# A token-major accumulation for the experts' output and for project_out, and one-hot tiles built ahead of low parts

### What does this kernel compute?

```
x = layer_norm(DN_ALPHA * x + mixer(x) @ w_out, ...)
...
u = jnp.take(u_tab, expert, axis=0)                 # 16384 experts, 8 heads x 16 picks per token
h = jax.nn.gelu(jnp.einsum('thkd,td->thk', u, xb))
v = jnp.take(v_tab, expert, axis=0)
y = jnp.einsum('thk,thkd->td', gate * h, v)         # (tokens, 1024)
x = layer_norm(DN_ALPHA * x + y, ...)
```

### Which lines change?

1. `v_block` swaps the sides: the gated activations of a token tile are now stationary (128 tokens, or 64 of the sample), the v table moves, 512 columns at a time. A block is 18 matmuls of 512 columns in place of 24 of 256 and 24 of 64. Tokens come out on partitions. The sample tile's two halves go to partitions 0 to 63 and 64 to 127 of bank 4, that is to the two column halves of the array.
2. `project_out` writes its sample tile in the same way.
3. The two phases behind the experts (copies to y_T, 24 transposes) are gone. residual_norm takes the scale of y as an argument; for the sample tile it adds the two halves with two DVE instructions of 64x512 in place of one of 64x1024.
4. In DVE's loop the one-hots of the next group come ahead of low(n) and gated_low; the product of the present group stays behind them.

```diff
@@ project_out, tensor
                             for n in range(2):
-                                last = nc.tensor.matmul(ps[0:r, 2 * i + n, :], ss[:, k, t0:t0 + r],
+                                row, bank = (0, 2 * i + n) if i < 2 else (SAMPLE * n, 2 * i)
+                                last = nc.tensor.matmul(ps[row:row + r, bank, :], ss[:, k, t0:t0 + r],
...
@@ residual_norm, moments(i)
-                    link(nc.vector.scalar_tensor_tensor(out=x, in0=x, scalar=ALPHA * W_SCALE,
-                                                        in1=ps[0:r, 2 * i:2 * i + 2, :].rearrange("p a b -> p (a b)"),
-                                                        op0=ALU.mult, op1=ALU.add))
+                    if i < 2:
...
+                    else:
+                        for e in range(2):
+                            half = x[:, 512 * e:512 * e + 512]
+                            last = nc.vector.scalar_tensor_tensor(
+                                out=half, in0=half, scalar=ALPHA * y_scale,
+                                in1=ps[SAMPLE * e:SAMPLE * e + SAMPLE, 4, :], op0=ALU.mult, op1=ALU.add)
+                        link(last)
@@ peer
-        with ExitStack() as ctx:
-
-            y_T = sb("y_T", [128, KT, T], ctx=ctx)
-            with phase() as (block, s):
-                @block.scalar
...
-            with phase() as (block, s):
-                @block.tensor
-                def _(pe):
-                    for i, (t0, r) in enumerate(TILES):
-                        for f in range(KT):
-                            nc.tensor.transpose(ps[0:r, 2 * i + f // 4, 128 * (f % 4):128 * (f % 4) + 128],
-                                                y_T[:, f, t0:t0 + r], ident[:])
-        residual_norm(layer, 1)
+        residual_norm(layer, 1, V_SCALE * G_SCALE)
@@ peer_experts, tensor, v_block
-                    for f in range(KT):
-                        for m, (vv, ww) in enumerate(((b_hi, w_hi), (b_hi, w_lo), (b_lo, w_hi))):
-                            lhs, g = vv[:, p, f, :], k % RING
-                            nc.tensor.matmul(ps[:, f // 2, 256 * (f % 2):256 * (f % 2) + 256], lhs, ww[:, g, 0:PROMPT],
...
-                            last = nc.tensor.matmul(ps[:, 4, SAMPLE * f:SAMPLE * f + SAMPLE], lhs, ww[:, g, PROMPT:T],
...
+                    parts = ((w_hi, b_hi), (w_hi, b_lo), (w_lo, b_hi))
+                    for i, (t0, r) in enumerate(TILES):
+                        for m, (ww, vv) in enumerate(parts):
+                            for e in range(2):
+                                row, bank = (0, 2 * i + e) if i < 2 else (SAMPLE * e, 2 * i)
+                                last = nc.tensor.matmul(ps[row:row + r, bank, :], ww[:, g, t0:t0 + r],
+                                                        vv[:, p, 4 * e:4 * e + 4, :].rearrange("p k d -> p (k d)"),
+                                                        start=(begin and m == 0), stop=(end and m == 2))
@@ peer_experts, vector
                 for n in range(total):
+                    for j in after.get(n - RING, ()):
+                        if j + 1 < 2 * GROUPS:
+                            hots(j + 1)
                     if n >= RING and not by_pool(n):
                         low(n)
                     if n >= RING and order[n][0] == "v":
                         gated_low(v_order.index(order[n][1]))
                     for j in after.get(n - RING, ()):
-                        if j + 1 < 2 * GROUPS:
-                            hots(j + 1)
                         multiply(j)
```

More of the change, by code:

```diff
@@ L145, in build @@
     eps = sb("eps", [128, 1])
-    w_eps = sb("w_eps", [128, 1])
+    y_eps = sb("y_eps", [128, 2])
     x_spill = nc.dram_tensor("x_spill", [128, 3, D], F32, kind="Internal").ap()
@@ L197, in _ @@
             nc.vector.memset(eps[:], EPS)
-            nc.vector.memset(w_eps[:], EPS * W_SCALE ** 2)
+            nc.vector.memset(y_eps[:, 0:1], EPS * W_SCALE ** 2)
+            nc.vector.memset(y_eps[:, 1:2], EPS * (V_SCALE * G_SCALE) ** 2)
             nc.vector.memset(w_ones[:], W_SCALE)
@@ L377, in _, with residual_norm @@
                     last.then_inc(s.out, 1)
-    def residual_norm(layer, which, ahead=()):
+    def residual_norm(layer, which, y_scale, ahead=()):
         with ExitStack() as ctx, phase("loaded", "step", "var", "std", "rs", "norm", "gain", "ready0", "ready", "ahead",
@@ L412, in moments @@
                     x, r = rows[i], ROWS[i]
-                    link(nc.vector.scalar_tensor_tensor(out=x, in0=x, scalar=ALPHA * W_SCALE,
-                                                        in1=ps[0:r, 2 * i:2 * i + 2, :].rearrange("p a b -> p (a b)"),
-                                                        op0=ALU.mult, op1=ALU.add))
+                    if i < 2:
+                        link(nc.vector.scalar_tensor_tensor(
+                            out=x, in0=x, scalar=ALPHA * y_scale,
+                            in1=ps[0:r, 2 * i:2 * i + 2, :].rearrange("p a b -> p (a b)"),
+                            op0=ALU.mult, op1=ALU.add))
+                    else:
[5 more added lines that the diff above has]
+                        link(last)
                     nc.vector.bn_stats(out=st[0:r, i, 0, :], in_=x[:, 0:512])
@@ L466, in deviation @@
                     act.wait_ge(s.var, i + 1)
-                    nc.scalar.activation(sd[0:r, i:i + 1], mv[0:r, i, 1:2], ACT.Sqrt, bias=w_eps[0:r, :]
+                    nc.scalar.activation(sd[0:r, i:i + 1], mv[0:r, i, 1:2], ACT.Sqrt, bias=y_eps[0:r, which:which + 1]
                                          ).then_inc(s.std, 1)
@@ L1119, in peer @@
             raw = sb("raw", [128, RING, KT, 128], ctx=ctx)
-            residual_norm(layer, 0, [(raw[:, n], query_block(layer, n)) for n in range(RING)])
+            residual_norm(layer, 0, W_SCALE, [(raw[:, n], query_block(layer, n)) for n in range(RING)])
             peer_experts(layer, raw)
-        with ExitStack() as ctx:
-            y_T = sb("y_T", [128, KT, T], ctx=ctx)
-            with phase() as (block, s):
-                @block.scalar
[L1127 to L1132, removed]
-            with phase() as (block, s):
-                @block.tensor
-                def _(pe):
-                    for i, (t0, r) in enumerate(TILES):
-                        for f in range(KT):
-                            nc.tensor.transpose(ps[0:r, 2 * i + f // 4, 128 * (f % 4):128 * (f % 4) + 128],
-                                                y_T[:, f, t0:t0 + r], ident[:])
-        residual_norm(layer, 1)
+        residual_norm(layer, 1, V_SCALE * G_SCALE)
     def query_block(layer, n):
@@ L1406, in v_block @@
                     p, k = n % RING, v_order.index(order[n][1])
-                    begin, end = k == 0, k == NK - 1
+                    g, begin, end = k % RING, k == 0, k == NK - 1
                     pe.wait_ge(s.w_hi, k + 1)
                     pe.wait_ge(s.w_lo, k + 1)
-                    for f in range(KT):
-                        for m, (vv, ww) in enumerate(((b_hi, w_hi), (b_hi, w_lo), (b_lo, w_hi))):
-                            lhs, g = vv[:, p, f, :], k % RING
-                            nc.tensor.matmul(ps[:, f // 2, 256 * (f % 2):256 * (f % 2) + 256], lhs, ww[:, g, 0:PROMPT],
-                                             start=(begin and m == 0 and f % 2 == 0), stop=(end and m == 2),
-                                             skip_group_check=True)
-                            last = nc.tensor.matmul(ps[:, 4, SAMPLE * f:SAMPLE * f + SAMPLE], lhs, ww[:, g, PROMPT:T],
-                                                    start=(begin and m == 0 and f == 0), stop=(end and m == 2),
-                                                    skip_group_check=True)
+                    parts = ((w_hi, b_hi), (w_hi, b_lo), (w_lo, b_hi))
[6 more added lines that the diff above has]
+                                                        start=(begin and m == 0), stop=(end and m == 2))
                     last.then_inc(s.blk, 1)
```

### What does the profiler show before the change?

How to read it: one execution, slowest core, us unless ns; L and a number is a source line. 1 busy time by engine, 2 the same in 40 slices (tenths; PEclk the granted TensorE clock), 3 DMA queues, 4 the chain that set the end, 5 groups by cost and what they waited for, 6 DMA issues and landing times. The chain is left out here.

```text
span 5373.7 us, 112312 instructions
## 1 busy us (share of the span) xinstructions
PE 4835.5 (90%) x48284; PEld 3622.7 (67%) x48284; DVE 3300.4 (61%) x6417; ACT 2186.4 (41%) x3029; POOL 660.8 (12%) x311
## 2 busy tenths in 40 slices
PE   7799999989687999999975879999998789999997
PEld 4477688975323676788954347768897357768896
DVE  3595768553544776677445259576854359577844
ACT  2475333434102673333432047533343257533343
POOL 0262000000100550000000026200000036100000
PEclk8899999999788999999987589999999789999998
DMA  2444444435154444444440244444443244444443
GB/s 85 129 161 153 138 143 137 156 124 185 52 175 137 145 162 144 143 139 143 159 151 11 62 127 155 156 138 145 136 155 132 90 125 158 153 138 146 136 158 122
DMA packets 289633, 725.93 MB, mean 135 GB/s; under 512 B 26003, under 2 KB 103396, under 8 KB 288116
## 3 DMA queue, kind: packets, MB, share of 16 engines
q1 hardware_dynamic: 289142, 718.74, 40.8%
HBM read 687.98 MB, written 30.67 MB: 134 GB/s over the span
## 5 line engine op out<-in xcount | busy, mean ns | idle before, releaser
L1495 DVE SCALAR_TENSOR_TENSOR b_lo<-raw,b_hi 128x1024 f16<-128x1024 f32 x808 | 989.8, 1225 | 1006.5 <-ACT b_hi L1316 1006.2
L1399 PE MATMUL ps<-x_hi,b_hi 128*128 128x320 f16 x4608 | 1381.4, 300 | 18.4 <-DVE b_lo L1495 16.7
L1400 PE MATMUL ps<-x_lo,b_hi 128*128 128x320 f16 x4608 | 1381.2, 300 | 0.0
L1401 PE MATMUL ps<-x_hi,b_lo 128*128 128x320 f16 x4608 | 1381.0, 300 | 0.0
L1316 ACT ACTIVATE b_hi<-raw 128x1024 f16<-128x1024 f32 x808 | 851.1, 1054 | 1089.7 <-PE ps L1416 1084.5
L1413 PE MATMUL ps<-w_hi,b_lo 128*128 128x256 f16 x4096 | 1118.2, 273 | 0.0
L1413 PE MATMUL ps<-w_lo,b_hi 128*128 128x256 f16 x4096 | 1118.1, 273 | 0.0
L1413 PE MATMUL ps<-w_hi,b_hi 128*128 128x256 f16 x4096 | 1118.0, 273 | 0.0
L1416 PE MATMUL ps<-w_hi,b_lo 128*128 128x64 f16 x4096 | 789.3, 193 | 0.0
L1416 PE MATMUL ps<-w_lo,b_hi 128*128 128x64 f16 x4096 | 789.3, 193 | 0.0
L1416 PE MATMUL ps<-w_hi,b_hi 128*128 128x64 f16 x4096 | 789.1, 193 | 0.0
(11 more groups left out here) (222 smaller groups left out, 7066.9 us busy)
## 6 DMA issues: line engine op xcount, KB each, us to landing
raw<-in_peer_uT SPq DMA_DIRECT2D x512, 512.0 KB, 3.3
raw<-in_peer_v SPq DMA_DIRECT2D x512, 512.0 KB, 3.3
raw<-in_peer_w_q SPq DMA_DIRECT2D x64, 512.0 KB, 5.4
w_in<-in_ret_w_in SPq DMA_DIRECT2D x48, 512.0 KB, 5.6
w_in<-in_sgu_w_in SPq DMA_DIRECT2D x32, 512.0 KB, 7.8
s_in<-in_state_ret SPq DMA_DIRECT2D x32, 512.0 KB, 4.5
out<-s_new SPq DMA_DIRECT2D x32, 512.0 KB, 3.0
w_in<-in_gla_w_in SPq DMA_DIRECT2D x24, 512.0 KB, 7.9
```

The source lines that it names most:

```text
L1399: nc.tensor.matmul(dst, b_hi[:, p, k, :], x_hi[:, k, :], start=(k == 0), stop=False)
L1400: nc.tensor.matmul(dst, b_hi[:, p, k, :], x_lo[:, k, :], start=False, stop=False)
L1401: last = nc.tensor.matmul(dst, b_lo[:, p, k, :], x_hi[:, k, :], start=False, stop=(k == KT - 1))
L1495: nc.vector.scalar_tensor_tensor(out=b_lo[:, p].rearrange("p k e -> p (k e)"), in0=raw[:, p].rearrange("p k e -> p (k e)"), scalar=scale_o ...
```

### What were the times without the change?

| | us |
|---|---|
| median of 3 runs | 5374.69 (5374.49 to 5376.14) |
| the profiled execution | 5375.43 |
| its span, first to last instruction | 5373.7 |

### Did it help?

The kernel now needs 1.7% less time.

The changed kernel takes 5285.18 us (median of 4 runs, 5284.87 to 5285.65) against 5375.15 us before: ratio 0.9833, interval 0.9816 to 0.985, 90 us less. The forecast was 5297, range 5279 to 5341. The profiled execution's span went from 5373.7 to 5283.7 us.

What follows compares the result with a forecast made beforehand. PE's stream was taken to set the pace in plain blocks, with late one-hots making PE wait at scatters. Terms 82 - 25 - 32 + 1 - 104 = -78 from 5375.4 gave 5297 us, range 5279 to 5341.

Steps and rivals of the forecast that it cites:

- v blocks, 512: Plain v blocks on PE: 3.32 us each becomes 3.48 through form changes, +82 us over 512 blocks (+72 to +92).
- project_out, 40 k-steps: In project_out, a k-step goes from 4.11 to 3.48 us, -25 us over 40 k-steps (-24 to -26).
- phases behind the experts, with the norm's extra instruction: Behind the experts: copies and transposes gone, 4 x 7.95 = -32 us; the norm's extra DVE instruction, +1 us.
- one-hots: Scatter stretches: one-hots ahead of the low part end PE's wait at the scatter, -104 us (-82 to -106).
- my 94 for that loop: Follow-up forecast: with one-hots back behind low parts, late scatters lose 23.6 us a layer, 94 in all, giving 5379.
- The claim that nothing is late next: Scatter stretches: with one-hots 2.7 us early and DVE's round 3.83 under 3.96, PE sets the pace.
- The prediction's words on the tolls that "come on top": In the v block: as many columns pass (7680), and form-change tolls add to what 48 small matmuls' fixed costs were.
- the scores' dearer entry: In the scores, the first 64-form record is 324 ns against 273, so entry may cost 0.05 us rather than 0.03.
- The rival in which the halves share only in part: Sample-tile pairs: a pair costs more than one matmul; at 0.27 us a pair, 5390 us; chance 6%.
- the 0.22 that the prediction gave as its sign of being wrong: Sample-tile pairs on PE: starts more than 0.22 us apart would show the prediction wrong.
- strict order, by the estimate above: Follow-up theory for halves one after the other: matmuls start in program order, five slots for three, 221 us more, 5506.

Runs made afterwards that it cites:

- the loop put back: The changed kernel with the one-hots back behind the low parts, as in the loop of before: 5370.63 us, ratio 0.9995.
- The turned order: The changed kernel with token tiles in reverse order in every second v block and k-step, so neighbours' sample tiles meet: 5240.28 us, ratio 0.975.
- the scatter inside a block: The kernel with token tiles in turns, the scatter moved in front of the next v block's middle tile: 5222.54 us, ratio 0.9719.

### Why was the prediction right, term by term?

| term | predicted | measured | from |
|---|---|---|---|
| v blocks, 512 | +82 | +74 | 3.464 - 3.320 each |
| project_out, 40 k-steps | -25 | -26 | 4.109 to 3.465 between k-steps |
| phases behind the experts, with the norm's extra instruction | -31 | -31 | last block's end to the norm's first transposes, 4 layers |
| one-hots | -104 | -105 | the scatter stretches, less the v blocks' own +0.144 |
| sum | -78 | -88 | of 90 measured |

**The one-hots.** Right in mechanism and size; the kernel with this edit alone gave 106 and the loop put back cost 85. The 9 us between my 94 for that loop and the 85 are no error of this term: 5 of them come from the form change, the rest from outside the scatter stretches. The claim that nothing is late next held in every kernel: the scatter's wait is 0.0 in all with the new order.

**The v block.** The mechanism was right (the same columns, two form changes on top), the size a little high: I took 3.48, the middle between 3.46 and 3.50, because one record of the scores was 324 ns long against 273. The block came at the lower end, 3.464, and this term carries 8 of the 12 us between forecast and result. The +0.144 is itself two things. Without the 0.226 that a joint saves, a block is 3.238, fifteen slots of 0.216. So the same 7680 columns cost 0.082 less in 15 slots than in 48 small matmuls (3.320), and the form changes put 0.226 on top. The prediction's words on the tolls that "come on top" leave the first out; its sum, taken from the k-step, holds both. The k-step of project_out with three matmuls struck out (4.11 - 0.65) was the exact price; the scores' dearer entry (324 ns against 273) did not carry over: with float16 and 512 columns the first records of the 64 form are 403 ns long against 379, and the entry costs 0.09 and 0.02. The turned order and its 0.226 per joint show that the toll is the form change.

**Pairs.** The rival in which the halves share only in part had 0.27 a pair. Rows of the changed kernel stand 0.21 and 0.24 apart, and leaving one half out saves nothing. The 0.24 is over the 0.22 that the prediction gave as its sign of being wrong, but it is the entry into the form: it stands there with one half in use too. Two matmuls of the 64 form took 0.43 in the kernel before, both in one half, and take 0.216 now, one in each. The Trainium skill gives 2.38 times for three column tiles ("TensorE: Matmul & The Clock Gate", Part 3); the 0.27 a pair that the prediction estimated from it is not what this stream of two tiles shows.

**project_out and the phases.** As worked out. Before, the norm's first instruction came 8.85 us behind the end of the experts in layer 1, now 1.08, where the prediction had 1.05.

**What is left of the 90.** About 2 us are in none of the four terms, and most of that is not the change's. From the last norm's first transposes to the end of the run it is 19.2 us in the profile before and 17.3 after, but 17.7 in the kernel that differs from before by the one-hots alone. The kernel before itself has medians of 5375.15, 5373.65 and 5372.96 us in its three groups of runs, which is as much.

The change as a whole hides two things of opposite sign. Its smallest edit, the moved one-hots, is worth all of the gain. The large rewrite, as it stands, costs 18 us with the early one-hots (5285.18 against 5267.58) and gains 3 at most without them. It pays once the sample tiles of neighbours meet, and even then the swap in the v blocks by itself hardly does: token tiles in turns are 7 us under the kernel with the old v block (5240.28 against 5246.85), and by the expectation some 4.5 of these come from project_out's joints. With the scatter inside a block it is 24 us.

### What carries over to other kernels?

Cost each edit of a change by itself, at PE's distance between starts, and look where an engine's stream holds work that depends on nothing recent behind work that has to wait: moving the one-hots ahead of the low part cost nothing and gave 105 us. Writing a 64-row tile as two column halves at once took 0.65 us off a k-step here. Entering and leaving the 64 form cost 0.226 us on PE each time, so such tiles belong next to each other in the stream. A swap of operands that leaves the number of moving columns alone had little to gain: fewer and larger matmuls saved 0.082 us of a block's 3.32, and one pass through the 64 form cost more than twice that.

### What the hardware did that I had not expected

- The two column halves of the array do not need alternating instructions. With three matmuls of one half and then three of the other in the program, their records pair up all the same, and the time rose by 2.5 us where strict order, by the estimate above, would have cost 221.
- A pair of 512 columns costs the same as one matmul to within 1 ns or so (v blocks of 3.464 against 3.461 us, runs of 5285.18 against 5285.05, with 1536 matmuls left out).
- The price of the form change for in and out, 0.226 us, was the same to within 3 ns for matmuls of the 64 form one after another in one half (project_out before: 4.109 less 18 slots at 3.238 / 15 leaves 0.223), for pairs, and with one half left idle. When a scatter follows in place of the next block, the way back costs the same 0.10.
